# Band attention's output projection on one Trainium2 core: seven half-size products for thirty-two, with weight sums and two modulation columns moved

**Trace summary.** One profiled execution on the slowest core, in us unless ns is written; L12 is line 12 of the kernel. 1 busy time (PEld: TensorE's weight loads), 2 busy tenths in 40 slices (PEclk: granted clock), 3 DMA queues, 4 the chain that ended last, 5 costly groups with the idle time before them and its releaser, 6 DMA issues.

```text
span 1949.3 us, 26046 instructions
## 1 busy us (share of the span) xinstructions
PE 1917.4 (98%) x11282; PEld 1364.8 (70%) x11282; DVE 1266.6 (65%) x1771; ACT 395.9 (20%) x821; POOL 34.2 (2%) x65
## 2 busy tenths in 40 slices
PE   9999999999999999999999999999999999999998
PEld 8886669944675796448854557888874466669973
DVE  5546748776747697766425877655555667846776
ACT  3323020000315100033123732111110112421110
POOL 0000000000000000000000000000000000000000
PEclk9999999999999999999999999999999999999999
DMA  6534855654453555532151012222224452224442
GB/s 258 199 151 187 351 206 195 223 230 162 178 193 122 207 205 221 220 137 105 67 216 44 1 44 79 95 87 87 86 87 159 179 211 109 87 96 169 168 173 86
DMA packets 27075, 296.24 MB, mean 152 GB/s; under 512 B 3200, under 2 KB 3488, under 8 KB 9936
## 3 DMA queue, kind: packets, MB, share of 16 engines
q1 hardware_dynamic: 19440, 261.83, 35.5%
q0 software_dynamic: 7520, 32.74, 4.8%
HBM read 293.48 MB, written 1.08 MB: 151 GB/s over the span
## 4 chain that ended last, share of the span: by engine, by line
PE 90%; DVE 8%; ACT 1%; issue 1%; DMA 0%; DVEq 0%; ACTq 0%; SPq 0%
PE bank L352 88%; PE bank L716 1%; DVE small L890 1%; PE bank L814 1%; DVE arena L911 1%; DVE arena L626 1%; DMA ring<-in_W 0%; DVE arena L511 0%; ACT arena L848 0%; DVE arena L904 0%; DVE arena L670 0%; DVE arena L727 0%; DVE arena L885 0%; DVE arena L1139 0%; DVE arena L2852 0%
## 5 line engine op out<-in xcount | busy, mean ns | idle before, releaser
L352 PE MATMUL bank<-arena 64*64 64x64 f32 (+6 forms) x4672 | 672.0, 324 | 11.4 <-DVE arena L511 2.4
L352 PEld LDWEIGHTS bank<-arena 128*128 128x128 f32 (+3 forms) x4672 | 454.2, 168 | 206.9 <-issue 166.8
L352 PE MATMUL bank<-HT,ring 128*128 128x256 f32 (+1 forms) x2176 | 371.3, 329 | 0.4 <-DVE HT L2693 0.4
L352 PEld LDWEIGHTS bank<-HT,ring 128*128 128x128 f32 x2176 | 326.8, 190 | 40.9 <-issue 11.9
L352 PE MATMUL bank<-ring,arena 128*128 128x512 f32 (+1 forms) x610 | 268.6, 593 | 0.0
L352 PEld LDWEIGHTS bank<-ring,arena 128*128 128x128 f32 (+1 forms) x610 | 114.5, 190 | 139.4 <-issue 139.0
L352 PE MATMUL bank<-arena,ring 128*128 128x128 f32 (+3 forms) x1190 | 194.5, 323 | 0.6 <-issue 0.6
L352 PEld LDWEIGHTS bank<-arena,ring 128*128 128x128 f32 (+2 forms) x1190 | 171.5, 189 | 16.6 <-issue 2.7
L352 PE MATMUL bank<-ring,HT 128*128 128x512 f32 (+1 forms) x384 | 148.4, 542 | 1.0 <-ACT HT L2067 0.8
L725 ACT ACTIVATE arena<-bank 128x512 f32<-128x512 f32 (+2 forms) x104 | 56.1, 569 | 366.1 <-PE bank L352 365.8
L352 PE MATMUL bank<-HT,arena 128*128 128x128 f32 (+2 forms) x816 | 130.3, 323 | 0.0
(11 more groups left out here) (351 smaller groups left out, 1649.9 us busy)
## 6 DMA issues: line engine op xcount, KB each, us to landing
ring<-in_W SPq DMA_DIRECT2D x111, 2048.0 KB, 7.8
arena<-in_adaT POOLq DMA_DIRECT2D x36, 512.0 KB, 4.9
arena<-in_W SPq DMA_DIRECT2D x5, 2048.0 KB, 11.9
ring<-in_W SPq DMA_DIRECT2D x6, 1536.0 KB, 8.8
ring<-in_W SPq DMA_DIRECT2D x4, 1024.0 KB, 9.3
arena<-in_rel POOLq DMA_DIRECT2D x1, 2048.0 KB, 7.9
arena<-in_rpb POOLq DMA_DIRECT2D x1, 2048.0 KB, 11.5
arena<-gate_rows POOLq DMA_DIRECT2D x1, 2048.0 KB, 16.0
```

Of the source, the lines that this page charges most:

```text
L352: return nc.tensor.matmul(out_, lhsT, rhs, start=start, stop=stop, skip_group_check=True)
```

**Timings so far.**

- time before, median (lowest to highest): 1949.93 us (1948.93 to 1952.03)
- profiled execution's own time; its span: 1951.06 us; 1949.3 us
- granted TensorE clock: 0.998 of full speed
- TensorE busy: 1917.4 us (98% of the span)
- VectorE busy: 1266.6 us (65%)
- chain that ended last: PE 90%, DVE 8%, ACT 1%, issue 1%
- a 2048 KB weight load, issue to landing: 7.8 us median
- a reduction of `dve_columns` (128x1024): 1225 ns mean, 72 of them

**Computes.**

```python
def chunk_band_attention(h, w_qkv, q_g, k_g, rel_bias):
    ...
    o = lax.map(one_chunk, jnp.arange(seq // CHUNK))
    return jnp.moveaxis(o, 0, 1).reshape(bsz, seq, C_WIDTH)

# first_block, layer 1
        mix = chunk_band_attention(h, attn_w_qkv[o], attn_q_g[o], attn_k_g[o], attn_rel_bias[o]) @ attn_w_out[o]
        x = x + mix
        hf = rmsnorm(x, norm_ffn_g[i])
        x = x + jnp.square(jax.nn.relu(hf @ mlp_w1[i])) @ mlp_w2[i]
        x = x + rmsnorm(p[i] @ ple_w_proj[i], ple_norm_g[i]) * jax.nn.sigmoid(x @ ple_w_gate[i])

# second block: the modulation vectors, which the kernel works out in columns under other work
        mod_l = (jax.nn.silu(c) @ w_ada[layer] + b_ada[layer])[:, None, :]
```

**Patch.** The 2 x 2 blocks of the projection (token tiles by halves of the inner dimension; halves of the inner dimension by halves of the output) are multiplied with seven products of four matrix multiplications each, in the order 1, 5, 6, 2, 3, 7, 4, into five banks. Products 2, 3 add into the banks of 1 and 5 after ScalarE has copied those out. VectorE makes four sums of attention outputs (128x512) and four of weights (128x2048): the first of the weights before the band's steps, two after the band's second step (one of them in place, in the ring), the last after the band. The ring slots of both weights are released only when these sums are made as well. The additions to the residual go through sums of banks: token tile 0 is complete after product 3, token tile 1 after product 4. The transposition of tile 0 stands inside product 4. Of the six columns that ran behind the band, three stay, one goes ahead of the k norm, one into the last group of layer 1's up projection, one into its down projection's first chunk.

```diff
--- before.py
+++ after.py
@@ -298,7 +298,7 @@
         PLAN = weight_plan()
         WAT = {name: i for i, (name, _) in enumerate(PLAN)}
         SLOTS, BEFORE = slot_plan([name for name, _ in PLAN])
-        SUMMED = {name for name, _ in PLAN if name.startswith(("down", "up", "cdown", "pgate")) or name in ("wout0", "wout1", "qkv0", "qkv1", "qkv2", "qkv3","win3", "win4", "win0", "win1") or name.startswith("cup") and name != "cup1.0"}
+        SUMMED = {name for name, _ in PLAN if name.startswith(("down", "up", "cdown", "pgate")) or name in ("aout0", "aout1", "wout0", "wout1", "qkv0", "qkv1", "qkv2", "qkv3","win3", "win4", "win0", "win1") or name.startswith("cup") and name != "cup1.0"}
 
 
         def at(name):
@@ -415,6 +415,68 @@
                     else:
                         last.then_inc(tensor_done, pe.one())
                     pe.mark(f"{label}{h}.{t}")
+
+        def pe_seven_out(l, ws, act, S, T, ready, between={}, order=(1, 5, 6, 2, 3, 7, 4)):
+
+            pss = {}
+            for j in order:
+                bank = {1: "x", 2: "x", 5: "z", 3: "z", 6: "y", 7: "w", 4: "v"}[j]
+                opens = j in (1, 5, 6, 7, 4)
+                w0 = ws(0)
+                w1 = ws(1) if j in (3, 7) else None
+                if j in (5, 6, 3, 7):
+                    pe.wait_ge(vector_done, at(f"{l} left{j}"))
+                if j in (5, 6, 7, 4):
+                    pe.wait_ge(vector_done, at(f"{l} right{j}"))
+                if j in (3, 2):
+                    pe.wait_ge(scalar_done, at(f"{l} m{5 if j == 3 else 1} out"))
+                if opens:
+                    pss[bank] = open_bank(f"{l} {bank}")
+                for k in range(4):
+                    if (j, k) in ready:
+                        ready[j, k]()
+                    left = act(k, 0) if j == 1 else act(4 + k, 0) if j == 2 else act(4 + k, 1) if j == 4 else S[{5: 0, 6: 1, 7: 2, 3: 3}[j]][:, k, :]
+                    right = {1: lambda: w0[:, k, :], 2: lambda: w0[:, 4 + k, :], 3: lambda: w1[:, 4 + k, :]}[j]() if j < 4 else T(j, w1)[:, k, :]
+                    last = mm(pss[bank][:, :], left, right, opens and k == 0, j not in (1, 5) and k == 3)
+                    if (j, k) in between:
+                        between[j, k]()
+                last.then_inc(tensor_done, pe.one())
+                pe.mark(f"{l} p{j}")
+                if j in (2, 7):
+                    pe.mark(f"slot of {l}{0 if j == 2 else 1}")
+                if j in (2, 3, 6, 7, 4):
+                    marks[f"{l} {bank}"] = marks[f"{l} p{j}"]
+
+        def act_seven_out(l, M1, M5):
+            for j, to, bank in ((1, M1, "x"), (5, M5, "z")):
+                act.wait_ge(tensor_done, at(f"{l} p{j}"))
+                activation(to, PS[banks.get(f"{l} {bank}", 0)][:, :], ACT.Copy).then_inc(scalar_done, act.one())
+                act.mark(f"{l} m{j} out")
+
+        def dve_out_right(l, j, to, a, b):
+            tt(to, a, b, ALU.subtract).then_inc(vector_done, dve.one())
+            dve.mark(f"{l} right{j}")
+
+        def dve_out_left(l, A11, A12, A21, A22, S):
+            tt(S[0], A21, A22, ALU.add).then_inc(vector_done, dve.one())
+            dve.mark(f"{l} left5")
+            dve.wait_ge(vector_done, dve.n)
+            tt(S[1], S[0], A11, ALU.subtract).then_inc(vector_done, dve.one())
+            dve.mark(f"{l} left6")
+            dve.wait_ge(vector_done, dve.n)
+            tt(S[3], A12, S[1], ALU.subtract).then_inc(vector_done, dve.one())
+            dve.mark(f"{l} left3")
+            tt(S[2], A11, A21, ALU.subtract).then_inc(vector_done, dve.one())
+            dve.mark(f"{l} left7")
+
+        def dve_out_sum(l, U, bank):
+            tt(U, U, full(dve, f"{l} {bank}")[:, :], ALU.add).then_inc(vector_done, dve.one())
+            dve.mark(f"read {l} {bank}")
+            dve.wait_ge(vector_done, dve.n)
+
+        def dve_out_add(h, t, src):
+            d = X[:, t, h * 512:(h + 1) * 512]
+            tt(d, d, src, ALU.add).then_inc(vector_done, dve.one())
 
         def pe_tile_block(wname, label, banks_of, tiles, ready, between={}):
 
@@ -2257,10 +2319,28 @@
                     act_rms("mod e" if i else "mix1", 0, four((JK5 if i else JK3)[:, 0, :]))
 
         def dve_mlp(i):
-            mixed = "aout" if i else "eout"
             def ready(t, halves=(0, 1)):
-                for h in halves:
-                    dve_add(mixed, h, [t])
+                if i == 0:
+                    for h in halves:
+                        dve_add("eout", h, [t])
+                elif t == 0:
+                    tt(AOU2, AOU, full(dve, "aout z")[:, :], ALU.add).then_inc(vector_done, dve.one())
+                    dve.mark("read aout z")
+                    dve.wait_ge(vector_done, dve.n)
+                    dve_out_add(1, 0, AOU2)
+                elif halves == (0,):
+                    dve_out_sum("aout", AOU, "w")
+                else:
+                    dve.wait_ge(scalar_done, at("aout m5 out"))
+                    tt(AOM5, AOU, AOM5, ALU.add).then_inc(vector_done, dve.one())
+                    dve.wait_ge(vector_done, dve.n)
+                    dve_out_add(1, 1, AOM5)
+                    tt(AOU, AOU, full(dve, "aout v")[:, :], ALU.add).then_inc(vector_done, dve.one())
+                    dve.mark("read aout v")
+                    dve.wait_ge(vector_done, dve.n)
+                    dve_out_add(0, 1, AOU)
+                if halves == (0,):
+                    return
                 dve.wait_ge(vector_done, dve.n)
                 dve.mark(f"ffn{i} x{t}")
 
@@ -2294,7 +2374,7 @@
                 dve.mark(f"up{i}.{p} joined")
                 if p < 3:
                     dve_row_sums(f"up{i}.{p + 1}", 0, up_pair(i, p + 1), slice(0, 512), US, (6, 3), prev=l)
-                dve_columns(1)
+                dve_columns(2 if i == 1 and p == 3 else 1)
                 dve.wait_ge(vector_done, dve.n)
                 dve.wait_ge(scalar_done, at(f"relu{i}.{p}"))
                 tt(a[:, :, 0:P], a[:, :, 0:P], a[:, :, 0:P], ALU.mult).then_inc(vector_done, dve.one())
@@ -2309,7 +2389,7 @@
                 dve_right_sums(f"down{i}", n, names, kt, M["right"])
                 if 1 <= n < 3:
                     dve_left_sums(f"down{i}", n + 1, HH[:, 8 * n + 8:8 * n + 16, :], M["left"][(n + 1) % 2])
-                dve_columns(((2, 2, 2, 1), (2, 2, 2, 0))[i][n])
+                dve_columns(((2, 2, 2, 1), (3, 2, 2, 0))[i][n])
                 if i and n == 2:
                     dve_mod_columns()
                     for t in (2, 3):
@@ -2398,6 +2478,10 @@
         QS = Arena(ar.at)
         QKS = [[QS.take(KT // 2, 512) for _ in range(4)]]
         QM1, QM5 = QS.take(512), QS.take(512)
+        AOU2 = JK3[:, 1, 0:512]
+        AOS = [VB.rearrange("p t (b k c) -> p (t b) k c", b=2, c=P)[:, j] for j in range(4)]
+        AOT = {5: QKS[0][0], 6: QKS[0][1], 4: QKS[0][2]}
+        AOU, AOM5 = JK3[:, 0, 0:512], JK3[:, 0, 512:1024]
         QKT = [arena[:, ar.at - 3840 + 512 * j:ar.at - 3328 + 512 * j].rearrange("p (k c) -> p k c", c=P) for j in range(4)]
         band_steps = []
         for g in range(8):
@@ -2470,7 +2554,15 @@
                 pe.wait_ge(scalar_done, at(f"read band o{k}"))
                 return QB[:, k, t * P:(t + 1) * P]
 
-            pe_token_pair(["aout0", "aout1"], "aout", band_out, between={(1, 1, 3): lambda: pe_turn_tile("ffn1", 0, XF)})
+            held = {}
+
+            def block(h):
+                if h not in held:
+                    held[h] = weight(f"aout{h}").rearrange("p (k c) -> p k c", k=KT)
+                return held[h]
+
+            pe_seven_out("aout", block, band_out, AOS, lambda j, w1: w1[:, 0:4, :] if j == 7 else AOT[j], {},
+                         {(4, 0): lambda: pe_turn_tile("ffn1", 0, XF)})
 
         def act_attn():
             act_rms("mix1", 1, four(JK3[:, 1, :]))
@@ -2500,6 +2592,7 @@
             act_table(ACT.Exp)
             act_pairs("band", band_steps, PB3, {1: last_values})
             act_table(ACT.Sqrt)
+            act_seven_out("aout", AOU, AOM5)
 
         def dve_attn():
             def ready(t):
@@ -2549,11 +2642,34 @@
                     dve_row_sums("k pair", 0, pairs[1], slice(0, 512), QKS, (6, 3), prev=l)
             dve.wait_ge(vector_done, dve.n)
             dve_norm_inverse("k3", INV3[:, 1, :])
+            dve_columns(1)
             normed(1, "k3", KB)
             dve_columns(1)
+            for x in range(2):
+                dve.wait_ge(*landed(f"aout{x}"))
+            w0, w1 = (place(f"aout{x}").rearrange("p (k c) -> p k c", k=KT) for x in range(2))
+            dve_out_right("aout", 5, AOT[5], w1[:, 0:4], w0[:, 0:4])
             dve.wait_ge(loaded["rel"], at("rel"))
-            dve_pairs("band", band_steps, PB3)
-            dve_columns(6)
+
+            def weight_sums():
+                dve.wait_ge(vector_done, dve.n)
+                dve_out_right("aout", 6, AOT[6], w1[:, 4:8], AOT[5])
```

(16 more changed lines are left out.)

**After the run.** Change in run time: +0.19%.

| | before | after |
|---|---|---|
| median (lowest to highest) | 1951.10 us (1948.93 to 1952.42, 12 runs) | 1955.21 us (1951.44 to 1957.09, 12 runs) |
| ratio, 95% interval | | 1.0019 [1.0011, 1.0026] |
| profiled execution: own time; span | 1951.06; 1949.3 us | 1956.87; 1955.0 us |

The changed kernel is slower by 0.19%, 3.7 us on 1951.1.

The account below looks back on a forecast made before the run. The prediction took TensorE to set the pace in the projection. From 1949.9 us it subtracted 1 us net projection gain and added 2.5 us for the up projection's column: about 1951.5 us, range 1948.3 to 1954.3.

Parts of the forecast that it names:

- Seven products save 3.5 us, of which about 1 us arrives: Output projection: one product fewer saves 3.5 us of TensorE time; additions and band sums leave 0.3 to 1.7 us net.
- The weight sums in the band: Band's start: two sums of 2.29 us against 4.61 us VectorE slack, first waiting for a late weight; 0.5 to 1.4 us lost.
- the dependent additions: Token tile 1's norm: last bank passes two dependent additions instead of one, idling TensorE before the second transposition; about 1 us.
- The column in the up projection's last group is 2.5 us more on the chain to the down projection's first sum: Layer 1: another column, two reductions of 1.22 us, delays a sum TensorE already awaits for 1.11 us; 2.5 us more.
- The sum ended there, at +1.5 us: Whole kernel: projection gain of 1 us against column loss of 2.5 us, 1949.9 to about 1951.5 us, no change within 0.2%.
- The other moved columns fall into idle VectorE time: Moved columns other than the up projection's last-group one: run while VectorE is idle, with no cost entered in the sum.
- The way to a slower kernel that the forecast called the strongest: Band: second weight lands so late that three early sums, 6.9 us, delay it; about 1956 us; slower overall given 0.10.

**Why the prediction was wrong.**

The main cause: two columns of the second block's modulation, VectorE's filler work, were put directly ahead of weight sums that TensorE waits for in the down projection of layer 1. One of them made a wait of 1.11 us one of 3.75 us, and the TensorE clock fell at it. With both columns placed earlier and everything else of the change kept, the kernel took 1948.84 us against 1951.21 before (ratio 0.9989 [0.9980, 0.9998]) instead of 1.0019; with the columns moved alone, and the old projection, it was slower by a ratio of 1.0032 [1.0019, 1.0044].

The forecast was 1951.5 us, 1.5 us above the 1949.9 us that three runs of the kernel before had given; measured were 1955.2 us. Twelve runs put the kernel before at 1951.1 us, so 1.2 of the 3.7 us that the forecast lacked lie in its base. The rest lies in its terms:

- *Seven products save 3.5 us, of which about 1 us arrives.* The mechanism was right, the size too small, and the error hid 1 us of the loss: from the value products ahead of the band to the second token tile's first product in the MLP TensorE gained 2.0 us (3.26 us late before, 1.27 us behind), and 2.0 to 2.1 us in three variants that keep the seven products and place the columns otherwise. The weight sums in the band cost 0.57 us (0.88 us instead of 0.31 us of waiting ahead of one transposition), where 0.5 to 1.4 us was put; the dependent additions made TensorE wait 0.50 us, where about 1 us was put.
- *The column in the up projection's last group is 2.5 us more on the chain to the down projection's first sum.* Right: the wait grew from 1.11 to 3.75 us, 2.64 us.
- *The sum ended there, at +1.5 us.* This is the step that failed. A term was missing: behind the wait of 3.75 us the granted clock was 0.89 on average over the four products that follow, which took 15.5 us instead of 13.8. That is 1.7 us, two thirds of the wait's own growth. The same products ran at full clock behind waits of 1.1 us, in the kernel before and in the two variants without that column.
- *The other moved columns fall into idle VectorE time.* Wrong for the third column of the down projection's first chunk. Before, VectorE did wait there, 4.06 us for ring weights; but the third column reused one of the two column buffers, and its weights came 12.2 us after their issue, so VectorE waited 9.86 us for them with the next chunk's sum behind it. In the changed kernel that cost TensorE 0.8 us. With the other column placed earlier TensorE came there sooner, and it cost 1.6 us (ratio 1.0000 [0.9991, 1.0009] where 0.9990 to 0.9994 was expected); with the old projection, and both columns where the change puts them, it cost nothing.
- *The sum put right:* -2.0 + 2.6 + 1.7 + 0.8 = +3.1 us by the profiles, one execution of each kernel, against 3.7 us by the ratio over all runs. The way to a slower kernel that the forecast called the strongest, a band held up by the second weight's late landing, did not occur: the sum ahead of the band waited 2.0 us for it, and the band lost 0.57 us.

What stays open is why the third column's weights took 12.2 us. A column's weights took 4.9 us in the median over the whole kernel before, but the two column loads that it issued in this same stretch (766 to 790 us) took 10.7 us in the median. So loads landed slowly in this stretch before the change too; what the third column added is that the work behind it had to wait for such a load. From 777.8 to 789.8 us the DMA engines of the changed kernel were 0.93 busy, with ring weights in flight, which fits contention, but no run isolated it.

**What to carry to other kernels.**

Before work is moved into an engine's idle time, ask what that engine makes next and who already waits for it: one column of 2.5 us ahead of a sum that was 1.1 us late cost its full length, and then 1.7 us again in clock (2.6 us with the columns moved alone). A longer wait of TensorE is to be priced with the products behind it, at the clock that the windows show there, and not by its length alone. Filler work that goes through a small ring of buffers needs its next load landed as well as an idle engine. Here the place decided the sign: with both columns in earlier groups of the up projection the change gained 2.1 us, with them ahead of the sums it lost 3.7 us.

**What the runs showed of the hardware.**

The clock's fall was not expected from so short a wait. Behind waits of 3.75, 3.75 and 3.84 us the same 32 instructions took 15.5, 16.4 and 15.5 us at a mean granted clock of 0.89, 0.84 and 0.89; behind 1.11 us they took 13.8 us at 1.00. In one profile, that of the columns moved alone, the fall came within the wait (0.77 over its 3.8 us) and cost 2.6 us; in the other two it came behind the wait and cost 1.7 us. The Trainium skill, "TensorE: Matmul & The Clock Gate", section "What's actually happening", says that the array's clock is halved behind idleness and full behind sustained activity, and names these two states. The traces agree: within such a stretch the clock reads 0.50 for some microseconds on end and 1.00 behind them, and the means lie between since only part of each stretch ran at half clock.

One long wait is not the only thing that comes ahead of a fall. In the first layer, between 183 and 246 us, no wait of TensorE is longer than 1.6 us, and yet the clock fell there once or twice in five of the six profiles (in the kernel before 0.76 over 183 to 190 us, with waits of 1.23 and 1.08 us among small products there). In the sixth, that of the columns moved alone, it stayed at 1.00 with waits of 1.23 and 1.09 us at the same place. A clock price read from one profile is therefore the price of that execution.
